# A hybrid decoder layer on 8 cores: the gate by rows, sums of the first block on TensorE, and the order of loads

## The edit

- The gate phase (`ple`) ran all tiles with the first 512 output columns, then all tiles with the second 512. Now a tile's two halves follow each other, and the final norm of a tile (`finsq`, `finrstd`, `fin`) comes one tile later.
- In the first block, LayerNorm's sum and sum of squares over the four channel groups were added on VectorE and then spread by one fp32 matmul each. Now four accumulating fp32 matmuls make each of them.
- In the first block, the inverse's update R + P R was a matmul and an addition on VectorE. Now a matmul with the identity adds R in PSUM, and ScalarE copies the result out.
- The sample states: the cast to bf16 is a unit of its own (`statesc`), laid earlier. The decay and the addition were 16 fused VectorE instructions a head; now GpSimd multiplies all 16 states in one instruction, and VectorE adds in four.
- The loads: the first weight group is issued after the third input tile has landed; the first two heads of the sample state are loaded at the sample tile's `at` unit and not in the projections.
- The last block: the first four up-projection units do their first 512 columns ahead of the fifth tile's transposes.
- The norms of the block after next stand earlier among the down-projection units, and the matmuls of the gates' prefix sums are merged over tiles.

```diff
@@ def delta_steps(b)
     for n in range(len(heads)):
         with_heads.insert(2 + n * 3, heads[n])
+        if n % 2 == 0:
+            with_heads[1 + n * 3] = with_heads[1 + n * 3] + [("statesc", b, sample, n // 2)]
@@ def ffn_units(b, extra)
-            out.append((8 * nt, [("up", b, i, q)] + ([("pin", b)] if i == 0 and q == 0 else [])))
+            out.append((8 * nt, [("up", b, i, q, 1) if b == LASTB and i == 0 else ("up", b, i, q)] + ([("pin", b)] if i == 0 and q == 0 else [])))
...
-        late.insert(1 + n * (len(late) - n) // (len(extra) - n), (2, us))
+        late.insert(1 + n * (len(late) - 5 - n) // (len(extra) - n), (2, us))
...
-        out.append((40, [("ple", b, t, 0)] + (fifth[t] if t < len(fifth) else [])))
-    out.append((40, [("ple", b, 0, 1)]))
-    for t in range(1, nt):
-        out.append((40, [("finsq", b, t - 1), ("finrstd", b, t - 1), ("ple", b, t, 1)] + [("fin", b, t - late_fin(b))] * (t >= late_fin(b))))
-    out.append((0, [("finsq", b, nt - 1), ("finrstd", b, nt - 1)] + [("fin", b, nt - 1)] * (late_fin(b) == 1)))
+        out.append((40, [("ple", b, t, 0)] + (fifth[2 * t] if 2 * t < len(fifth) else [])))
+        out.append((40, ([("finsq", b, t - 1), ("finrstd", b, t - 1)] if t else []) + [("ple", b, t, 1)] + (fifth[2 * t + 1] if 2 * t < len(fifth) else []) + ([("fin", b, t - 1)] if t else [])))
+    out.append((0, [("finsq", b, nt - 1), ("finrstd", b, nt - 1)] + [("fin", b, nt - 1)] * (b == LASTB)))
@@ def norm_order_last(nt)
     for x in range(nt + 3):
+        if x == nt + 2:
+            out[-1] += [("up", q) for q in range(4)]
@@ TensorE
+            elif kind == "ln" and u[2] in (1, 2) and b == 0:
+                name = "lnm" if u[2] == 1 else "lnq"
+                o = take(name, b, 0, readers=2 if u[2] == 1 else 1)
+                for k in range(4):
...
+                    ins = pe.matmul(o, lhsT=odiv_f[:], rhs=conv_rows(0, 512)[:, k, :] if u[2] == 1 else lnsq_b0[k], start=k == 0, stop=k == 3)
...
                 for h in range(4):
-                    ins = pe.matmul(o[:, tcols(h)], lhsT=PT[:, h, :], rhs=R[:, h, :], start=True, stop=True)
+                    if b == 0:
+                        pe.matmul(o[:, tcols(h)], lhsT=ident_b[:], rhs=R[:, h, :], start=True, stop=False)
+                    ins = pe.matmul(o[:, tcols(h)], lhsT=PT[:, h, :], rhs=R[:, h, :], start=b > 0, stop=True)
@@ ScalarE
+            elif kind == "rup" and b == 0:
+                t, lvl = u[2], u[3]
+                act_at.wait_ge(*filled("rup", b, t, lvl))
+                act.activation(out=hb4(Rm[lvl % 2][:]), in_=bank("rup", b, t, lvl), func=AF.Identity).then_inc(*drains("rup", b, t, lvl))
...
-                act.activation(out=sg[(h * nt + t) % 2][:], in_=bank("pg", b, t, h), func=AF.Sigmoid).then_inc(*drains("pg", b, t, h))
+                act.activation(out=sg[h][:], in_=bank("pg", b, t, h), func=AF.Sigmoid).then_inc(*drains("pg", b, t, h))
@@ VectorE
+                dve_at.wait_ge(*done("S0f_dec", h))
                 for g4 in range(4):
                     dve_at.wait_ge(*filled("s", b, t, h, g4))
-                    for s4 in range(4):
-                        s = g4 * 4 + s4
-                        ins = dve.scalar_tensor_tensor(out=S0f[h % 2][:, s, :], in0=S0f[h % 2][:, s, :], scalar=egts[:, s, h:h + 1], in1=bank("s", b, t, h, g4)[:, tcols(s4)], op0=ALU.mult, op1=ALU.add)
-                    ins.then_inc(*drains("s", b, t, h, g4))
+                    rows = S0f[h % 2][:, g4 * 4:g4 * 4 + 4, :].rearrange("p s v -> p (s v)")
+                    dve.tensor_tensor(out=rows, in0=rows, in1=bank("s", b, t, h, g4), op=ALU.add).then_inc(*drains("s", b, t, h, g4))
@@ GpSimd
-                load_weights(0)
...
+                if b == 0 and t == 1 and w == "mix":
+                    pool_at.wait_ge(*done("xf_in2", 0))
+                    load_weights(0)
...
+                pool.tensor_tensor(out=S0f[h % 2], in0=S0f[h % 2], in1=egts[:, :, h:h + 1].to_broadcast([128, 16, 128]), op=ALU.mult).then_inc(*sig("S0f_dec", h))
...
-                if t == 0:
+                if (t, h) in ((0, 0), (nt - 1, 1)):
                     at_group("wp", b, h)
@@ SyncE
             elif kind == "gfin":
                 sp_at.wait_ge(*filled("qkv", 0, 5, last_range(0)))
                 sp.dma_start(out=gfin_bc[:], in_=g_fin.to_broadcast([128, D])).then_inc(*landed("gfin", 0))
+            elif kind == "at" and b == 0 and u[2] == npt:
                 for h in range(2):
                     sp.dma_start(out=uniA[:, h * 4096:(h + 1) * 4096].bitcast(F32), in_=st_S[h]).then_inc(*landed("S0f_in%d" % h, h))
```

More of the change, by code:

```diff
@@ L242, in norm_units @@
     return out
-def late_fin(b):
-    return 2 if b < LASTB else 1
 def ffn_units(b, extra):
@@ L349, in schedule @@
         order = norm_order_last(nt) if b == LASTB else norm_order(nt)
-        fins = [("fin", b - 1, t) for t in range(sum(BLOCKS[b - 1]) - 2, sum(BLOCKS[b - 1]))] if b else []
+        fins = [("fin", b - 1, t) for t in range(sum(BLOCKS[b - 1]) - 1, sum(BLOCKS[b - 1]))] if b else []
         for step in order[:nt]:
@@ L355, in schedule @@
                 yield fins.pop(0)
-        left = [[(kind, b, t, "ffn") for kind, t in step] for step in order[nt:]]
+        left = [[("up", b, 0, t, 0) if kind == "up" else (kind, b, t, "ffn") for kind, t in step] for step in order[nt:]]
     for us in left:
@@ L602, in build_once @@
     convx = uniA[:, 0:1024].bitcast(F32).rearrange("p (k n) -> p k n", n=128)
+    lnsq_b0 = (sqt[0][:], sqt[1][:], sg[1][:], sg[0][:])
     def part(main, extra, c0, c1):
@@ L647, in ubp, with up_rngs @@
         return ubp5[i % 2] if b == LASTB else ubp4[i % 2]
+    def up_rngs(u):
+        return [(r, c) for r, c in enumerate(rngs(u[1])) if len(u) < 5 or r == u[4]]
     def last_range(b):
@@ L805, in pe_program @@
                 pe_at.wait_ge(*done("cf_g", b))
[L806 to L811, removed]
+                for v, c0, c1 in [(0, 0, npt * 4)] + [(1, npt * 4, nt * 4)] * ns:
+                    pe.matmul(o[:, c0:c1], lhsT=Um[v][:], rhs=cf[:, 1, c0:c1], start=True, stop=True)
+                    pe.matmul(o[:, 32 + c0:32 + c1], lhsT=Bsum[v][:], rhs=cf[:, 1, c0:c1], start=True, stop=True)
                 ins = pe.matmul(o[0:npt * 4, 128:256], lhsT=cf[:, 1, 0:npt * 4], rhs=Um[0][:], start=True, stop=True)
@@ L860, in pe_program @@
                     banks.held.discard(banks.of[(name, b, u[3])][0])
+            elif kind == "ln" and u[2] in (1, 2) and b == 0:
+                name = "lnm" if u[2] == 1 else "lnq"
+                o = take(name, b, 0, readers=2 if u[2] == 1 else 1)
+                for k in range(4):
+                    if u[2] == 1:
+                        pe_at.wait_ge(*drained("cconv", b, k, 0))
+                    else:
+                        pe_at.wait_ge(*done("lnsq", b, k, 0))
+                    ins = pe.matmul(o, lhsT=odiv_f[:], rhs=conv_rows(0, 512)[:, k, :] if u[2] == 1 else lnsq_b0[k], start=k == 0, stop=k == 3)
+                ins.then_inc(*fills(name, b, 0))
+                banks.held.add(banks.of[(name, b, 0)][0])
             elif kind == "ln" and u[2] == 2:
@@ L1035, in pe_program @@
                 i, q = u[2], u[3]
-                if i == 0 and q == 0:
-                    for t in range(nt):
-                        pe_at.wait_ge(*drained("hT", b, t, "ffn"))
                 if q == 0:
                     weights(("wu", b, i))
-                for r, (c0, c1) in enumerate(rngs(b)):
+                for r, (c0, c1) in up_rngs(u):
+                    if i == 0 and q == 0:
+                        for t in range(c0 // 128, c1 // 128):
+                            pe_at.wait_ge(*drained("hT", b, t, "ffn"))
                     o = take("up", b, i, q, r, readers=nreaders(b, r), ring=ring_of("dense", b))
@@ L1231, in act_program @@
                         act_at.wait_ge(*reader)
-                    for k in range(3):
+                    for k in range(3 if b else 4):
                         act_at.wait_ge(*drained("cconv", b, k, r))
-                        act.activation(out=(sqt[0], sqt[1], sg[1])[k][:, 0:n], in_=conv_rows(r, n)[:, k, :], func=AF.Square).then_inc(*sig("lnsq", b, k, r))
-                elif u[2] == 1:
+                        act.activation(out=(sqt[0], sqt[1], sg[1], sg[0])[k][:, 0:n], in_=conv_rows(r, n)[:, k, :], func=AF.Square).then_inc(*sig("lnsq", b, k, r))
+                elif u[2] == 1 and b:
                     act_at.wait_ge(*done("lnsqsum", b, 0, r))
@@ L1305, in act_program @@
                 act.activation(out=egts.rearrange("p s h -> p (s h)"), in_=bank("eg", b, t)[:, 0:64], func=AF.Exp).then_inc(*drains("eg", b, t))
-            elif kind == "statesv":
+            elif kind == "statesc":
                 h = u[3]
@@ L1515, in dve_program @@
                 cv = conv_rows(r, n)
-                if u[2] == 0:
+                if u[2] == 0 and b:
                     if r:
@@ L1579, in dve_program @@
```

(22 more changed lines are left out.)

## The computation

```python
h = _rmsnorm(x, norm_mix_g)
u = h @ w_in
c_val, c_gate, qkv, z, b_in, a_in = _split_cols(u)
conf_out, conf_buf_new = _conformer_conv(c_val, c_gate, conf_buf, conf_dw_w, conf_dw_b, conf_ln_g, conf_ln_b)
qkv_c, dn_buf_new = _causal_dwconv(qkv, dn_buf, dn_conv_w)
...
o, S_new = _gated_delta_chunked(q, k, v, g, beta, S.astype(jnp.float32))
o = _rmsnorm(o, dn_norm_g) * jax.nn.silu(z.astype(jnp.float32).reshape(Bn, L, DN_HEADS, DN_HEAD_DIM))
...
x = x + jnp.concatenate([conf_out, o], axis=-1) @ w_out
up, ffn_buf_new = _causal_dwconv(_rmsnorm(x, norm_ffn_g) @ w_up, ffn_buf, ffn_conv_w, ffn_conv_b)
gate, val = jnp.split(up, 2, axis=-1)
x = x + (jax.nn.silu(gate) * val) @ w_down
x = x + (p @ w_ple) * jax.nn.sigmoid(x @ w_ple_gate)
```

## Baseline

| | before |
|---|---|
| time, median of 3 | 1441.6 us (1437.58 to 1473.61) |
| profiled execution, its own time | 1444.95 us |
| profiled execution, span of the slowest core | 1443.6 us |
| PE busy | 1176.2 us (81%) |
| DVE busy | 728.4 us (50%) |
| ACT busy | 557.9 us (39%) |
| POOL busy | 372.0 us (26%) |
| chain that ended last | PE 65%, issue 11%, DVE 10%, ACT 8%, DMA 4%, POOL 2% |

### One profiled run, no edit

How to read it: one execution, slowest core, us unless ns; L and a number is a source line. 1 busy time by engine, 2 the same in 40 slices (tenths; PEclk the granted TensorE clock), 3 DMA queues, 4 the chain that set the end, 5 groups by cost and what they waited for, 6 DMA issues and landing times.

```text
span 1443.6 us, 38107 instructions; the slowest of 8 cores (1432.7 to 1443.6 us)
## 1 busy us (share of the span) xinstructions
PE 1176.2 (81%) x14294; PEld 649.3 (45%) x14294; DVE 728.4 (50%) x1350; ACT 557.9 (39%) x1121; POOL 372.0 (26%) x872
## 2 busy tenths in 40 slices
PE   3775353698799998987999989777899997899995
PEld 1433343344355553443555545544455543455442
DVE  3333567532466655624667556233676656333225
ACT  2352232224544424336455243336555233233104
POOL 4330523111444221213333212013344212112001
PEclk9878556698899999988999999888999999899998
DMA  8842032453465588823665896322554696545551
GB/s 145 167 89 70 17 146 77 129 89 68 77 130 105 110 170 180 169 54 79 112 126 104 172 194 146 61 49 57 110 98 89 112 161 180 92 90 106 97 109 73
DMA packets 33903, 159.15 MB, mean 110 GB/s; under 512 B 4218, under 2 KB 9406, under 8 KB 19902
## 3 DMA queue, kind: packets, MB, share of 16 engines
q0 software_dynamic: 18720, 113.94, 45.1%
q1 hardware_dynamic: 15006, 42.79, 8.7%
HBM read 255.79 MB, written 15.58 MB: 188 GB/s over the span
## 4 chain that ended last, share of the span: by engine, by line
PE 65%; issue 11%; DVE 10%; ACT 8%; DMA 4%; POOL 2%; DVEq 0%; ACTq 0%; SPq 0%; POOLq 0%
PE pb L1044 19%; PE pb L1085 11%; PE pb L758 7%; PE pb L1031 4%; PE pb L854 3%; PE pb L1068 2%; PE pb L743 2%; PE pb L1111 2%; PE pb L747 2%; PE pb L917 2%; PE pb L936 1%; ACT sig L1342 1%; PE pb L732 1%; DMA gates<-gT 1%; PE pb L922 1%
## 5 line engine op out<-in xcount | busy, mean ns | idle before, releaser
L1044 PE MATMUL pb<-hTf,wr 128*128 128x512 bf16 x1408 | 333.8, 384 | 8.3 <-ACT sig L1342 4.8
L1044 PEld LDWEIGHTS pb<-hTf,wr 128*128 128x128 bf16 x1408 | 131.7, 99 | 147.9 <-issue 19.0
L1085 PE MATMUL pb<-wr,uniA 128*128 128x512 bf16 x704 | 160.5, 379 | 0.5 <-ACT sig L1342 0.5
L758 PE MATMUL pb<-hTa,wr 128*128 128x512 bf16 x512 | 146.3, 440 | 12.8 <-POOL uniA L1855 5.8
L1085 PEld LDWEIGHTS pb<-wr,uniA 128*128 128x128 bf16 x704 | 66.8, 98 | 73.1 <-issue 1.1
L1288 ACT ACTIVATE PTm<-pb 128x512 bf16<-128x512 f32 x98 | 58.4, 596 | 104.5 <-PE pb L917 104.3
L758 PEld LDWEIGHTS pb<-hTa,wr 128*128 128x128 bf16 x512 | 52.1, 109 | 91.0 <-issue 55.7
L1717 DVE SCALAR_TENSOR_TENSOR uniA<-pb,consts_sb,sig 128x512 bf16<-128x512 f32 x88 | 62.0, 746 | 52.4 <-ACT sig L1342 52.2
L1579 DVE CAST Pm<-pb 128x512 bf16<-128x512 f32 x81 | 55.6, 686 | 51.4 <-PE pb L922 51.2
L1333 ACT ACTIVATE uniC<-pb 128x512 bf16<-128x512 f32 (+1 forms) x66 | 37.0, 560 | 106.5 <-PE pb L1044 106.5
L1771 POOL DMA_DIRECT2D wr<-w_up x44 | 26.2, 596 | 199.7 <-PE pb L1044 145.7
(11 more groups left out here) (350 smaller groups left out, 2172.7 us busy)
## 6 DMA issues: line engine op xcount, KB each, us to landing
wr<-w_up POOLq DMA_DIRECT2D x44, 1024.0 KB, 8.5
wr<-w_in POOLq DMA_DIRECT2D x24, 1024.0 KB, 9.7
wr<-w_down POOLq DMA_DIRECT2D x16, 1024.0 KB, 8.7
wr<-w_pg POOLq DMA_DIRECT2D x8, 1024.0 KB, 10.4
y_p<-uniC SPq DMA_DIRECT2D x16, 512.0 KB, 3.1
uniC<-x_p SPq DMA_DIRECT2D x13, 512.0 KB, 7.8
uniA<-x_p SPq DMA_DIRECT2D x13, 512.0 KB, 19.7
wr<-w_down POOLq DMA_DIRECT2D x8, 768.0 KB, 8.3
```

Of the source, the lines that this page charges most:

```text
L758: ins = pe.matmul(o[:, 0:c1 - c0], lhsT=w[:, kc, (c % 4) * 128:(c % 4 + 1) * 128], rhs=hta(c0, c1)[:, kc, :], start=kc == 0, stop=kc == 7)
L1044: ins = pe.matmul(o[:, 0:c1 - c0], lhsT=wbuf(("wu", b, i))[:, kc, q * 128:(q + 1) * 128], rhs=htf(c0, c1)[:, kc, :], start=kc == 0, stop=k ...
L1085: ins = pe.matmul(bank("down", b, h, t), lhsT=act_rows(t * 128, t * 128 + 128)[:, k0 + kk, :], rhs=wbuf(("wd", b, h, g))[:, kk, :], start= ...
```

## A guess before measuring

TensorE's order of work was taken to bound most of the span (81% busy), other engines three places. Savings of 6, 10, 9, 3, 5 and 3 us sum to 36, one less kept for new ordering waits: 1407 us, range 1390 to 1427.

## Measured

The kernel now needs 2.9% less time.

| | before | after |
|---|---|---|
| median time | 1441.09 us (4 runs) | 1397.07 us (4 runs, 1396.36 to 1401.86) |
| ratio, 95% interval | | 0.9709 (0.9677 to 0.9742) |
| span of the profiled slowest core | 1443.6 us | 1395.1 us |

The account below looks back on a forecast made before the run.

Parts of the forecast that it names:

- Inputs ahead of the weights: Opening: the third input tile lands 15.86 us late beside a weight load; loading inputs first saves 6 us.
- Gates ahead of the state: Opening: the gates wait 16.52 us behind 2 MB of state on their queue; putting the state behind saves 10 us.
- The first block: First block's delta rule, 120 to 260 us: relieving VectorE, less partly hidden fp32 sums on TensorE, saves 9 us.
- 20 updates of 0.68 us: First block's delta rule: inverse updates taken from VectorE, with about as much ScalarE work added.
- The last block's up-projection 3 us earlier: Last block: starting the first up-projection with the first 512 columns saves 3 us.
- The end: Last block's end: row by row ScalarE and VectorE overlap, VectorE's 5 us a row sets the pace; saves 5 us.
- Earlier blocks and block 3's norms 3 us: Earlier blocks, their gate phases bound by TensorE, and block 3's norms together save 3 us.
- The other side, 1450 us: First block: fp32 sums and GpSimd's multiply cost 25 us, the rest gives little; slower by over 2% had chance 0.03.

## Looking back

### Why the prediction was right, and where it was not

The prediction said 1407 us, range 1390 to 1427; the time was 1397. The direction and the place of most of the gain held. The main cause of the outcome is that waits of TensorE went. The largest part went where the first block's arithmetic relieved VectorE: with the three arithmetic changes of that block alone, the stretch from the first sample head to the output projection took 91.0 us against 108.4, the same as with the whole change (91.3), and the kernel was 13 us faster (8 to 19). The order of loads alone brought as much (13 us, 10 to 17), the gate by rows alone 11 us (7 to 15) and the merged prefix sums alone 9 us (5 to 13). The four add up to 46 us, the whole change gave 42 (37 to 47). The earlier start of the last block's up-projection and the norms moved among the down-projections had no run of their own.

That the time came within 10 us of the forecast is in part luck. The forecast was too low by 8 us in the first block's stretch and left out the merged sums (9 us); it was too high by 3 us for the loads and 2 for the up-projection, and left out a loss of 5 us in block 2's gate phase. These errors cancel in part.

- **Inputs ahead of the weights, 6 us forecast.** Right. The first projection matmul moved from 29.9 to 24.0 us, since the third input tile's transfer was done by about 11 and not 18 us.
- **Gates ahead of the state, 10 us forecast.** Right in mechanism, a little large. The write of the gates took 6.5 us until it could be read back, against 16.52 before, when 2 MB of state went ahead of it on the queue. TensorE's stretch from the first projection to the first GLU matmul lost 8.6 us, 7.1 with the loads alone. With both moves of the loads alone the kernel gained 13 us and not 16.
- **The first block, 9 us forecast, 17 measured.** This term was mis-sized, and it is the main miss. The prediction charged 11 us for six more fp32 sums, taking 1.9 to 2.0 us for each. It took this from a row that stood at a granted clock of 0.5, the 1.2 GHz level, after 7.89 us of idle time; with the change the sums stood at 0.83 and 1.00 and took about 1 us each, 8.2 us for all eight against 3.95 for two: 4.2 us more, not 11. And the sums were what gained most. With only the states' and the inverse's changes the stretch was 101.5 us; taking LayerNorm's additions from VectorE as well was worth 10.5 us more (8.1 core by core), through one wait of TensorE behind them, 11.29 us in that kernel (9.6 to 11.4 on the 8 cores) and none with the sums on TensorE. The prediction listed "20 updates of 0.68 us" of the inverse as a relief of the same kind. It was worth 1 us: ScalarE's copy takes 0.60 us in the same dependency, so the chain is hardly shorter.
- **The last block's up-projection 3 us earlier.** It did start 2.9 us sooner after the output projection (11.8 to 8.9 us). But the 128 columns of the fifth tile, done after the four units and not between them, wait 1.63 us for VectorE's copy of their transposes, and the up-projection phase grew from 118.5 to 120.6 us. Up to the down-projection 0.6 us is left (133.1 to 132.5). The saving was booked without what it moved.
- **The end, 5 us forecast.** 4.9 us, but for another reason than said. The prediction let VectorE's 5 us a row set the pace; the row took 4.76 us (first matmuls at 1372.65 and 1377.41 us), in which TensorE was busy all the time and VectorE 4.47 us. So TensorE set the pace, if narrowly, and the gain is that the turns of ScalarE and VectorE no longer run on after the last matmul (14.2 to 9.3 us).
- **"Earlier blocks and block 3's norms 3 us".** Wrong by omission. The merged prefix sums had no term at all, and with them alone the kernel was 9 us faster (5 to 13): in block 1, eight fp32 matmuls of 4 columns took 1.9 us at a granted clock of 1.00 and 3.5 us at 0.50, and two of 16 columns took 0.6. Over the four blocks the medians of these groups fell by 6.5 us. Against that, block 2's gate phase got 5 us longer, for TensorE waited 5.04 us for the second half's weights; the prediction did not ask when the second half's weights land.
- **The other side, 1450 us.** It priced the fp32 sums ahead of the inverse's short steps and GpSimd's wide multiply beside VectorE at 25 us. The multiply took 4.08 us, and in the kernel that still had LayerNorm's additions on VectorE two of them took 5.50 us beside it, against 2.25 us for two before. With the sums on TensorE these additions are gone, and the 16 additions of the states, with one input in PSUM, take 0.68 us each. So each of the two parts makes the other worth more.

**What the parts do to each other.** With the first block's arithmetic alone, 21.6 us were gained by the end of its output projection and 13 to 15 kept. Two later output projections then waited 4 us each for ScalarE's last sigmoid, for PSUM's turn had shifted by two banks, onto the bank of the last gate tile. The whole change uses the same banks, and there the wait is 0.41 us: by rows, ScalarE has next to no backlog left at the end of the gate phase. With the rows alone the same was seen on the same bank, in block 3: its output projection waited 3.98 us in the kernel before and 0.41 us by rows. No run has the first block and the rows together with nothing else.

What remains open: in the stretches from the output projections of blocks 0 and 1 to their up-projections the whole change gained 6.6 and 6.7 us, core by core. The first block's arithmetic alone gained 4.0 and 4.4 there, though its edits are all in the first block's units, and the merged sums alone 2.5 and 0.7. Why the first reaches so far is not shown. Nor is why block 0's up-projection then takes 5.2 us longer (118.1 to 123.3).

### What to carry to other kernels

Where engines run in order, look for the queue that another engine's next instruction waits behind, and price a move by the wait that it ends: LayerNorm's moved additions were 9.7 us of VectorE's time before (2.18, 2.25, 0.89, 2.20 and 2.20 us) and ended a wait of TensorE of 7.89 us, 11.29 us with the states moved already, while 13.6 us of inverse updates moved to ScalarE ended nearly none. Before charging a matmul with a row's duration, read the granted clock at that row; in a stretch of waits it may be half of what the changed kernel will have. When a loop is turned, ask when each of its operands now has to be there, and when units are reordered, check which PSUM bank the next phase will get.

### What the runs showed of the hardware

**Tiny fp32 matmuls cost their weight loads.** The timeline of the weight loads in the kernel before, with its queue full:

```profile
336.21 1.78 PEld L808 LDWEIGHTS pb<-cf,U_p 128*128 128x128 f32 x8 [2.83 <-issue]
337.87 1.83 PEld L811 LDWEIGHTS pb<-cf,ones_f 128*128 128x128 f32 x8
```

A matmul of 4 columns in fp32 took 0.46 us at a granted clock of 0.50 (1.84 us for four), and weight loads filled 3.49 of the 3.70 us from 336.00. In the first block of the same kernel, at a granted clock of 1.00, eight of them took 1.85 us, 0.23 us each, and in the kernel with merged sums one of 16 columns took 0.22 us from start to start at the same clock. The number of matmuls and the clock set the time, not the columns.

**VectorE's additions of two SBUF inputs slow down beside GpSimd.** GpSimd's and VectorE's timeline in the kernel before, the first rows in the first block, the last in the second block with GpSimd idle:

```profile
165.35 1.97 POOL L1926 TENSOR_TENSOR uniA<-xt,Bsel 128x1024 bf16<-128x1024 bf16 x1
167.29 1.89 POOL L1926 TENSOR_TENSOR xt<-xt,Bsel 128x1024 bf16<-128x1024 bf16 x1
167.54 2.18 DVE L1526 TENSOR_TENSOR sig<-uniC 128x512 f32<-128x512 f32 x1
...
336.61 0.68 DVE L1526 TENSOR_TENSOR sig<-uniC 128x512 f32<-128x512 f32 x1
```

The same addition took 0.68 us with GpSimd idle and 2.18 us begun while GpSimd ran the 1.89 us multiplication. In the kernel after, additions with one input in PSUM stand beside such a multiplication:

```profile
158.08 1.99 POOL L1943 TENSOR_TENSOR uniA<-xt,Bsel 128x1024 bf16<-128x1024 bf16 x1
158.14 2.47 DVE L1648 TENSOR_TENSOR uniA<-uniA,pb 128x512 f32<-128x512 f32 x4
```

The Trainium skill, page "SBUF — State Buffer", section "Who interferes with whom", says that a VectorE instruction with two SBUF inputs contends with a GpSimd instruction that reads SBUF, and that one with at most one SBUF input outside the 2-port modes does not. The traces here agree: 2.18 against 0.68 us for the first kind, and 0.68 us each for the four state additions of the second.
